# Attention steps of seven units instead of nine, and chosen keys turned two heads at a time

### What does this kernel compute?

```python
def prompt_layer(x, ...):                  # 512 tokens
    hq, hf, hi, hgate, nq, kv, ngates, ngate = split_proj(x, w_in)
    o_hg, S = hgrn2_mix(hq, hf, hi, hgate, S0, lb, hg_norm_g)        # recurrent heads
    kc, vc = compress(rows[:, :, 0], ...), compress(rows[:, :, 1], ...)   # 31 compressed keys
    o_cmp = softmax(q @ kc) @ vc            # compressed branch
    o_slc = attention over chosen blocks    # 8 blocks of 64 and 16 to choose: all of them, causal
    o_win = attention over the last 512     # causal
    o_nsa = (g0 * o_cmp + g1 * o_slc + g2 * o_win) * silu(ngate)
    y = layer_norm(ALPHA * x + concat(o_hg, o_nsa) @ w_out)

def sample_layer(x, cache_kv, ...):        # 8 sequences, one token each
    past = cache_kv[page_table]             # 4096 rows of 4 kinds x 4 key heads x 64
    # compress all of past to 255 keys and values, attend to them, sum their weights by block,
    # take the 16 best blocks of 64 rows for each of the 4 key heads, attend to those rows,
    # attend to the 512 rows of cache_win, then gate, project and normalise as above
```

### Which lines change?

1. **Seven units a step.** The units become: 0, the compressed branch; 1, query tile 0 for both branches; 2, query tile 1 for both; 3 and 4, tiles 2 and 3 of the chosen branch; 5 and 6, tiles 2 and 3 of the window branch. A joined unit has the keys of both branches side by side, so 256 and 512 columns. `share` deals the projection out over seven slots, in the last step over all seven (before, over the first eight of nine).
2. **Compressed branch.** Its keys stand in a block diagonal tile `kbd` (128 rows, the two heads' 32 columns side by side, zeros elsewhere): four products of 64 columns over all 128 rows. The weights of the four query tiles are transposed at once, one 128 x 128 transposition for each head; the values stand in `vcm`, one copy for each query tile in its own 32 rows and zeros elsewhere, so eight products of 128 columns over 128 rows.
3. **Chosen keys.** A new step `fetch` on ACT copies a quarter's keys out of `KV` into `Kc`, where the heads lie side by side. PE turns two heads at once: one piece of four transpositions of 128 columns for a quarter, at the place of the former second piece. POOL waits for the copies of keys and values in place of the two turned pieces.
4. **Smaller edits.** `cneg` and the turned compressed weights lie in `old`, `cneg` is made after the last transposition of `old`; POOL clears `kbd` and `vcm` at the phase's start; the 16 gathers of `page` follow in one row behind POOL's last scaling; `x_read` rises at each of the last strip's pieces.

```diff
-    STEPS, NU = 2 * G, 1 + 2 * NQT
+    STEPS, NU = 2 * G, 2 * NQT - 1
...
         if i + 1 < STEPS:
-            parts = [(q_strip(i + 1), n) for n in (3, 3, 3, 3, 4)] + [(ng_strip(i), 4)] * 4
+            parts = [(q_strip(i + 1), n) for n in (5, 5, 6)] + [(ng_strip(i), 4)] * 4
         else:
-            parts = [(ng_strip(i), 2)] * 8
+            parts = [(ng_strip(i), n) for n in (3, 3, 2, 2, 2, 2, 2)]
...
+            brs, qt = ((None, None), ((0, 1), 0), ((0, 1), 1), ((0,), 2), ((0,), 3), ((1,), 2), ((1,), 3))[u]
+            return i, hp, g, brs, qt
...
+        WHOLE = {0: None, 4: 0, 6: 1}
...
+                if brs is None:
+                    for qr in range(NQT):
+                        mm = nc.tensor.matmul(pS[U % 2][:, 0, 64 * qr:64 * qr + 64], q[i % 2][:, qr * P:(qr + 1) * P],
+                                              kbd[:, hp].rearrange("p a n -> p (a n)"), start=True, stop=True)
+                else:
+                    n = (qt + 1) * P
                     for par in range(2):
                         rows = slice(par * DH, (par + 1) * DH)
-                        if br is None:
-                            out, keys = pS[U % 2][:, par, 32 * qr:32 * qr + PCMP], kcT[rows, hp, :]
-                        else:
-                            n = (qt + 1) * P
-                            out, keys = pS[U % 2][:, par, 0:n], Kr[rows, 2 * br + hp, 0:n]
-                        mm = nc.tensor.matmul(out, q[i % 2][rows, qr * P:(qr + 1) * P], keys, start=True, stop=True)
+                        mm = nc.tensor.matmul(pS[U % 2][:, par, 0:len(brs) * n], q[i % 2][rows, qt * P:(qt + 1) * P],
+                                              Kr[rows, 2 * brs[0] + hp:2 * brs[-1] + hp + 1:2, 0:n],
+                                              start=True, stop=True)
...
-                if br is None:
-                    for qr in range(NQT):
-                        mm = nc.tensor.transpose(pT[0:PCMP, qr * P:(qr + 1) * P], cs[:, par, qr, 0:PCMP], ident)
+                if brs is None:
+                    mm = nc.tensor.transpose(pT[:, 0:P], cs[:, par].rearrange("p q n -> p (q n)"), ident)
...
-                    for par in range(2):
-                        h = 2 * hp + par
-                        mm = nc.tensor.matmul(pO[par * DH:(par + 1) * DH, :], vc[0:PCMP, h * DH:(h + 1) * DH],
-                                              PTc[0:PCMP, par, :], start=True, stop=False)
+                    for qr in range(NQT):
+                        for par in range(2):
+                            h = 2 * hp + par
+                            mm = nc.tensor.matmul(pO[par * DH:(par + 1) * DH, qr * P:(qr + 1) * P],
+                                                  vcm[:, qr, h * DH:(h + 1) * DH], PTc[:, par, :],
+                                                  start=(qr == 0), stop=False)
...
-            (2, 8): "keys0", (2, 10): "keys0odd", (3, 8): "keys1", (3, 10): "keys1odd",
-            (0, 7): "KEYS2", (0, 9): "KEYS2ODD", (1, 7): "KEYS3", (1, 9): "KEYS3ODD",
+            (2, 8): "fetch0", (2, 10): "keys0", (3, 8): "fetch1", (3, 10): "keys1",
+            (0, 7): "FETCH2", (0, 9): "KEYS2", (1, 7): "FETCH3", (1, 9): "KEYS3",
...
                 if 4 * b + q:
-                    for key in QUARTERS[q - 1]:
-                        bank, k = place[key, b if q else b - 1]
-                        pool.wait_ge(tr[bank], k + 1)
                     pool.wait_ge(v_r, 4 * b + q)
+                    pool.wait_ge(k_c, 4 * b + q)
...
-            def keys(q, par):
+            def keys(q):
 
                 def do(b):
-                    if par == 0:
-                        pe.wait_ge(g_in, 512 * b + 128 * (q + 1))
-                    bank = free((QUARTERS[q][par], b))
+                    pe.wait_ge(k_c, 4 * b + q + 1)
+                    bank = free((QUARTERS[q], b))
                     for hp in range(2):
                         for t in range(2):
                             n = SL if 2 * q + t == NT - 1 else P
                             j = 2 * hp + t
-                            mm = nc.tensor.transpose(tb[bank][0:DH, j * P:j * P + n], KV[0:n, t, 2 * hp + par, 0:DH],
+                            mm = nc.tensor.transpose(tb[bank][:, j * P:j * P + n],
+                                                     Kc[0:n, t, 2 * hp:2 * hp + 2, :].rearrange("p h d -> p (h d)"),
                                                      ident[0:n, 0:n])
...
+            def fetch(q):
+                def do(b):
+                    act.wait_ge(g_in, 512 * b + 128 * (q + 1))
+                    if 4 * b + q:
+                        bank, k = place[QUARTERS[q - 1], b if q else b - 1]
+                        act.wait_ge(tr[bank], k + 1)
+                    A(Kc[:], KV[:, :, :, 0:DH], ACT.Copy).then_inc(k_c, 1)
+                return do
```

More of the change, by code:

```diff
@@ L1039, in _ @@
                     scale(U)
-                u = U - (STEPS - 1) * NU
-                if 1 <= u:
-                    for r in range(2 * u if u > 1 else 0, min(2 * u + 2, CD)):
-                        page(r)
+            for r in range(CD):
+                page(r)
         @block.vector
@@ L1176, in _ @@
                     compressed()
+            v.wait_ge(turned, NKV + 1)
+            V.tensor_scalar(cneg, cm, -NEG, NEG, ALU.mult, ALU.add).then_inc(cn, 1)
             v.wait_ge(cn, 2)
@@ L1753, in newest @@
                 return lambda b: empty_keys(eng, (f"NEWEST{hp}", b), KwT[:, hp, :], WIN, (ss, b + 1))
[L1755 removed]
+            return {**{QUARTERS[q]: chosen(q) for q in range(4)}, **{f"NEWEST{hp}": newest(hp) for hp in range(2)}}
         @block.scalar
```

187 lines of the change are left out of this document (100 added, 87 removed).

### What does the profiler show before the change?

How to read it: one execution, slowest core, us unless ns; L and a number is a source line. 1 busy time by engine, 2 the same in 40 slices (tenths; PEclk the granted TensorE clock), 3 DMA queues, 4 the chain that set the end, 5 groups by cost and what they waited for, 6 DMA issues and landing times. The chain is left out here.

```text
span 2144.5 us, 25222 instructions
## 1 busy us (share of the span) xinstructions
PE 2097.1 (98%) x9767; PEld 1411.3 (66%) x9767; DVE 908.1 (42%) x1887; ACT 575.1 (27%) x1067; POOL 627.5 (29%) x671
## 2 busy tenths in 40 slices
PE   8999999999989999999998999999999999899997
PEld 7888888888878887777775555455554554444442
DVE  0354544545430014444446354554545545231227
ACT  0232133303300013322233333434344334200013
POOL 0000000000010003333334546676766765242000
PEclk9999999999999999999998999999999999999999
DMA  5222212222221321111114535566564665634214
GB/s 195 87 79 89 89 70 83 87 88 95 84 90 60 118 80 40 59 40 40 40 40 121 174 109 152 151 196 185 157 192 142 199 186 187 234 126 153 80 79 158
DMA packets 68675, 248.37 MB, mean 116 GB/s; under 512 B 11252, under 2 KB 28864, under 8 KB 56800
## 3 DMA queue, kind: packets, MB, share of 16 engines
q1 hardware_dynamic: 35048, 136.44, 18.0%
q0 software_dynamic: 32256, 106.46, 16.5%
q10 hardware_dynamic: 1280, 4.23, 0.5%
HBM read 226.46 MB, written 20.63 MB: 115 GB/s over the span
## 5 line engine op out<-in xcount | busy, mean ns | idle before, releaser
L292 PE MATMUL pj<-xT,strips 128*128 128x260 f32 x2304 | 519.6, 384 | 6.8 <-DMA xT<-d_xT 6.8
L1513 PE MATMUL dpH<-XT,w 128*128 128x512 f32 x1024 | 508.3, 604 | 0.7 <-DVE XT L1718 0.7
L292 PEld LDWEIGHTS pj<-xT,strips 128*128 128x128 f32 x2304 | 434.5, 191 | 71.0 <-issue 6.7
L779 PE MATMUL mpj<-xT,strips 128*128 128x260 f32 x1280 | 314.0, 390 | 7.4 <-ACTq L976 6.4
L1460 POOL DMA_INDIRECT KV<-d_cache,gi x256 | 244.9, 956 | 222.4 <-PE dtb L1614 140.6
L779 PEld LDWEIGHTS mpj<-xT,strips 128*128 128x128 f32 x1280 | 233.1, 191 | 66.6 <-issue 27.5
L1513 PEld LDWEIGHTS dpH<-XT,w 128*128 128x128 f32 x1024 | 167.1, 190 | 109.4 <-issue 105.8
L1718 DVE COPY XT<-dtb 64x512 f32<-64x512 f32 x256 | 174.9, 683 | 142.3 <-PE dtb L1490 140.6
L1719 ACT ACTIVATE XT<-dtb 64x512 f32<-64x512 f32 x256 | 152.7, 596 | 220.5 <-PE dtb L1490 220.2
L1002 POOL COPY PT<-old 64x256 f32<-64x256 f32 x16 | 9.8, 613 | 628.8 <-ACTq L976 627.9
L1021 POOL TENSOR_SCALAR old<-old,rd 128x128 f32<-128x128 f32 (+3 forms) x114 | 121.5, 1078 | 186.9 <-DVE rd L1125 186.9
(11 more groups left out here) (296 smaller groups left out, 2224.2 us busy)
## 6 DMA issues: line engine op xcount, KB each, us to landing
strips<-d_w_in SPq DMA_DIRECT2D x60, 1024.0 KB, 5.0
xT<-d_w_out SPq DMA_DIRECT2D x4, 4096.0 KB, 13.3
d_win_sample<-Wt SPq DMA_DIRECT2D x8, 1024.0 KB, 5.5
Xr<-d_w_out SPq DMA_DIRECT2D x2, 4096.0 KB, 13.6
Wt<-d_win SPq DMA_DIRECT2D x8, 896.0 KB
xT<-d_xT SPq DMA_DIRECT2D x8, 520.0 KB, 10.1
Sold<-d_state SPq DMA_DIRECT2D x8, 512.0 KB, 5.4
vB<-v_rows ACTq DMA_DIRECT2D x8, 512.0 KB, 6.7
```

The source lines that it names most:

```text
L292: mm = nc.tensor.matmul(pj[b][:, a, 0:TH], w[b][:, k, :], xT[:, k, a * TH:(a + 1) * TH], start=(k == 0), stop=(k == KT - 1))
L779: mm = nc.tensor.matmul(bank(s)[:, n, 0:TH], w[s % 2][:, k, :], xT[:, k, n * TH:(n + 1) * TH], start=(k == 0), stop=(k == KT - 1))
L1513: mm = nc.tensor.matmul(pH[g % 2][:], w1[:, g % 2, n, :], XT[g % 2][:, jp, :, r:r + HSUB], start=(n == 0), stop=(n == NS - 1))
```

### How long did it take before?

| | |
|---|---|
| median of 3 runs | 2144.38 us |
| the profiled execution | 2146.48 us |
| its span in the trace | 2144.5 us |
| PE, matmul | 2097.1 us, 98% |
| PE, weight load | 1411.3 us, 66% |
| DVE | 908.1 us, 42% |
| ACT | 575.1 us, 27% |
| POOL | 627.5 us, 29% |

### What did the forecast say?

PE was taken to bound the kernel. Attention steps 12.9, last step 0.6, chosen keys 16.6 and the wait 7.6 sum to 37.7 us off the profiled 2146.5: 2108.8, less 2.1 for the median, say 2107 us, range 2097 to 2121.

### What happened to the run time?

Change in run time: -1.6%.

The changed kernel takes 2112.56 us (median of 8 runs, 2106.83 to 2113.92) against 2144.82 (8 runs, 2142.13 to 2148.07) of the kernel before, run beside it: ratio 0.9842, 95% interval 0.983 to 0.9855, 32.3 us less. The profiled executions differ by 36.5 us (2109.97 against 2146.48). 2107 us was forecast, with a range of 2097 to 2121.

What follows compares the result with a forecast made beforehand.

Steps and rivals of the forecast that it cites:

- Joining: Attention steps: two units fewer save 0.20 for tile 1, 0.41 for tile 0 and 0.42 in changes of kind.
- the compressed branch: Attention steps: fewer transpositions save 0.65 us a step, scores over 128 rows 0.16, values 0.00.
- The choice of the dearer scores by 128 rows: Attention steps: eight compressed score passes priced like transpositions at 0.108 each, 0.86 us in all, saving 0.16.
- the bound below (0.50): Attention steps: compressed scores at 0.063 us a pass would take 0.50 us and save 0.52.
- rival 2: Compressed products cost by pass as transpositions do: values 1.73 us, total 2113, or 2114 with scores no cheaper; chance 0.13.
- The thought about ACT: Last attention step: ACT's strip emptying and tangent delay the last transposed weights by 1.26 us, leaving 0.6 gained.
- the width is free: Chosen keys: a transposition costs the same with weights 64 or 128 wide, so one piece a quarter is saved.
- the copy on ACT costs nothing: Last phase: the copy to `Kc`, 0.63 us each on ACT, finds its data landed and stays hidden.
- Rivals 3, 4 and 5: Joined units make PE wait: 2123 us, 0.10; POOL bounds last phase: 2124, 0.05; ACT stands at the copy: 2171, 0.05.
- The wait behind the last compression: Last phase, seventh sequence: PE's 6.50 us wait shrinks to 1.0 and the clock stays up, 7.6 us gained.
- Rival 1: The gather behind the last compression stays late, queued behind the same weights; gives back 7.6 us: 2114 us, chance 0.15.
- slack: Wait behind the last compression: earlier gather and later PE request, less the copy, make 4.9 to 5.5 us against 6.50.

Runs made afterwards that it cites:

- the repeat: The changed kernel unchanged, run once more beside the other variants: 2112.13 us, ratio 0.9838 against the kernel before.
- the two later edits of the engines' lists: Against the changed kernel: last step's projection spread 3,3,3,3,2,2 (2108.34 us); last step's first-branch values held until the last unit's weights are transposed (2110.61 us).

### Why was the prediction right, and where its steps were not?

The time and the range held, but that the time came so close is in part luck: errors of opposite sign stand in the sum. 37.7 us were forecast, 36.5 measured between the profiles. The attention gave 16.7 where 13.5 stood. The last phase gave 19.8 where 16.6 + 7.6 stood: the wait, with the lower clock behind it, grew by about 0.5 instead of giving 7.6 (1.9 us gained from the sixth to the seventh scores, 2.4 in a sequence without a wait; the wait itself grew by 1.24, and against it stands the one of 0.89 that is gone and that the sum had not counted), and the other stretches gave 20.3.

*Attention steps.* The step fell by 2.10 where 1.84 stood in the sum. Scores 0.84 (0.86 predicted), values 1.02 (1.00) and transpositions 0.11 (0.11) were right to a few hundredths. Joining gave 1.14 for 1.03, the compressed branch 0.95 for 0.81; what it gave beyond the forecast is the edge of 0.14 that row halves cost. The choice of the dearer scores by 128 rows was right; the bound below (0.50) and rival 2's values (1.73) were not met.

*First and last step.* Here the sum was mis-drawn. All seven places from scores to scores were priced at 1.84, and the last at 0.6. But the first of these was 4.2 shorter, because the 16 value passes of its chosen branch, which stood inside the first step before (825.80), now stand behind the second step's first scores (834.70, 2.30 us to the next start); the last step's end has that work in addition, where PE has little to put in between. In all, from the first compressed scores to the last phase, 15.7 us were gained in the profile (17.2 in the repeat), 13.5 predicted. The thought about ACT was right as a wait (emptying and tangent, 0.60 + 0.64, then the copy for which PE waits 1.91), yet taking it out of the last slot gave no shorter waits, since the wait moved one slot ahead. What the tail costs depends more on the clock: 1.5 us between two profiles of one kernel.

*Keys.* The period fell by 2.39 where 2.07 stood. The pieces account for 1.99: eight took 4.17 us, four take 2.18, with 0.87 for the last (0.78 predicted). The other 0.4 lies in the groups around them. Two passes ahead of a piece 64 wide took 1.03 in the kernel before, and 0.86 ahead of a raw piece:

```profile
1495.71 1.02 PE L1513 MATMUL dpH<-XT,w 128*128 128x512 f32 x2
1496.57 0.60 PE L1490 MATMUL dtb<-const,xT 128*128 128x128 f32 x4
1497.01 1.02 PE L1513 MATMUL dpH<-XT,w 128*128 128x512 f32 x2
```

The piece of the earlier trace rows follows at 1498.04. After, six passes ahead of a piece of `Kc` take 2.57, which is 0.43 each, without such an edge. The products of a whole sequence add up to 58.0 us before and 57.8 after, start to start, the raw pieces to 14.6 and 14.5. The prediction's "the width is free" held inside a piece and missed this edge. That the copy on ACT costs nothing held: ACT is busy 36.21 of 86.00, and no wait of PE stands in the steady sequences. Rivals 3, 4 and 5 did not happen, and neither did rival 2.

*The wait behind the last compression.* This is the step of the prediction that failed: 7.6 us stood in the sum for it. Rival 1 (chance 0.15) is the one that came true. The prediction counted slack as if the landing followed the gather's start by a fixed time. Measured from the sixth scores, the gather did start 39.95 us later where it had been 43.15, so 3.2 earlier (the sum had twice 2.1). But it landed at about the same point (ACT took its copy up at 62.4, and PE had been released at 62.1 before), because at 38.70, as before, SP had let 4 MB of weights go, and the 4 MB of `x` and 2 MB of the norm now came 2 us earlier too (45.24 against 47.19), since the passes that release them end earlier in a shorter sequence. PE asked at 55.4, not 1.3 later than before but about when it had (55.6). What the landing does follow is the issue of the weights: 1841.81 - 1818.08 = 23.7 us behind it, 1874.01 - 1850.59 = 23.4 before, and 23.3 to 24.5 in all ten traces in which these weights go ahead of the gather, while from the gather's own start it is 19.0 to 23.4. The 8.4 MB of weights and `x` alone are 20 us at the 414 GB/s that the changed kernel's trace shows from 1830 to 1842 (an estimate from these two numbers); the gather's own rows come on top. Rival 1's reason ("may queue behind the same weights") was right and was given too little weight against the earlier start. Holding all three loads back removed this wait, which shows that they are its cause; that the norm's load is not, the run with it alone later shows. Which of the other two weighs more was not tried.

*Median and profile.* The prediction carried over 2.1 us between the profiled run and the median of the kernel before. In the runs beside the changed kernel that profile lay 1.7 above the median, and the profile of after lies 2.6 below its own: of the 4.2 us by which the profiled gain exceeds that of the medians, about 1.3 is the chance wait in the former. Another 1.7 may be the end of the kernel: from the last scores to the end the profile of after shows 161.8 us, as does that of before, but its repeat 163.5, and ten of the eleven other variants 163.3 to 163.5. The rest would fit the spread by the clock, but no run separates it.

### What carries over to other kernels?

When a change makes a stretch shorter, the transfers released inside it come sooner as well: ask of a late landing how many bytes are already under way when it starts, and when those were issued, not only how much sooner it starts itself. Here moving the loads took another 6 to 8.6 us off, while neither of the two later edits of the engines' lists gave a gain beyond the noise. The load that was moved must be traced to whoever waits for it in order. The price of a unit of work is not only its passes but its edges, and these are measured best by taking one form back in place and reading start to start.

### What did the runs show of the hardware?

- Sixteen short passes of 31 columns on alternating halves of the rows took 1.02 us, eight of 64 columns over all 128 rows, half of them zeros, 0.84; the edges of a group on half the rows cost 0.14 us more in this kernel.
- After 5 us in which PE was busy 1.70 and 1.37 us, the granted clock came back from its lower level (1.2 GHz) to the upper at different times in two profiles of one kernel with the same waits: the last 16 value passes of the attention took 4.07 us in one and 2.37 in the other. Behind one wait of 2.61 us 32 passes took 3.62 us in one and 5.32 in the other. The spans of that kernel spread over 7 us, the longer ones at the lower mean clock.
- Eight gathers issued in 10 us landed 19 to 23 us after the first was issued with 8 to 10 MB of plain loads under way, and 23.3 to 24.5 us after the first of these loads; with the loads held back they had landed 12.9 to 13.9 us after the first was issued. A plain load of 4 MB beside eight gathers took over 16 us. Both held whole engines in order behind them.
- Two 512-column passes took 0.86 us ahead of transpositions of 128-wide weights and 1.03 ahead of those of 64-wide ones.
